# Three places for gate and up weights in a fixed order of experts, and two weight subtractions moved in the routing

## Chip, core and metric

One core of a Trainium2 chip runs the whole kernel. The metric is the device time of one execution in microseconds (us), median over runs.

## What is computed

One layer of a hybrid model on 1040 tokens of width 1024 (16 meta tokens and 1024 others): RMS norm, a projection into an S5 scan, an HGRN2 recurrence and a differential attention, an output projection, and then a mixture of experts in two levels. The change lies in the mixture of experts alone:

```
group_prob = softmax(t @ w_group + b_group)              # 4 groups, the best one is taken
ev, ei = top_k(in_group_logits, 2)                       # 2 of its 4 experts
ew = softmax(ev) * gp
for e in range(16):
    he = silu(t @ w_gate[e]) * (t @ w_up[e])             # 1024 -> 512
    y = y + gates[:, e:e+1] * (he @ w_down[e])           # 512 -> 1024
```

The last step is an RMS norm; the meta tokens are cut off. All is float32; the products run as split ones (high part and rest).

## The kernel before, in words

The kernel computes only the chosen pairs of token and expert. The routing (`dve_route`, `pe_route`) counts the tokens of each expert, sorts the 2048 pairs by expert and cuts them into blocks of 128 rows of one expert. How many blocks an expert has depends on the data, so the expert stage is a loop over pairs of blocks with a length read at run time (`blocks`). Experts come in their order 0 to 15.

For each block TensorE runs eight products for gate and up (chunks `gu` 0 to 7, 128 of the 1024 input columns each, both matrices side by side, 1024 columns wide) and four for down (`down` 0 to 3). A chunk's weights pass through a ring of four places: ScalarE casts the float32 chunk to its high part (`higher`, L2323), then VectorE or GpSimd subtracts it from the chunk, which gives the low part (VectorE at places 0 to 2 of four, L2375, GpSimd at place 3, L2220). A product is six matmuls (L2277): rows high by weights high, rows low by weights high, rows high by weights low. ScalarE may cast into a place as soon as TensorE has counted the chunk that lay there (`chunk_used`). So each block of 12 chunks has nine subtractions on VectorE and three on GpSimd.

The work of the engines in block b, in the order of their queues:

- TensorE: turn the hidden rows (L2302), gate and up products of block b+1, turn the token rows of b+2 (L2257), down products of b.
- ScalarE: registers of the block, casts of the 12 chunks (and the high part of the hidden rows, L2360, behind the fourth), SiLU of b+1 (L2332), high part of the token rows of b+2 (L2328).
- VectorE: registers, three subtractions, scaling of the last block's outputs (L2401), low part of the hidden rows (L2442), three subtractions, three subtractions, the product of the hidden layer (L2393), low part of the token rows (L2381).
- GpSimd: registers, gather of the rows of b+2 (L2204, L2207), subtraction, three columns copied (L2213 to L2215), subtraction, adding scatter of the outputs (L2247), subtraction.
- SP: loads of the weights.

The registers are read from tables in SBUF that VectorE wrote in the routing. `buffers` reads, with `value_load` (L2191), the number of the weight buffer (0 or 1) for block b and for block b+1. A `value_load` shows in the trace as a TENSOR_LOAD with some register operations behind it, in the queue of its engine.

The weights of an expert (gate and up 4 MB, down 2 MB) have two buffers. SP goes through the blocks: at each it reads six registers (expert, buffer, whether the expert is new, and three counts of `chunk_used` at which the two halves of gate and up and the down buffer are free) and issues five DMAs, which are skipped where the expert is not new. The next expert's gate and up weights can so be loaded once the last but one expert's are used. The first two experts are loaded ahead of the loop.

In the routing VectorE subtracts chunk 0 of the first block (`dve_weights_lower` with place 0) while TensorE counts, ahead of `rank_done`; chunks 1 and 2 come behind the row numbers of the gather (`slots_ready`). GpSimd subtracts chunk 3 ahead of its wait for these row numbers. L1975 is VectorE's product of one-hot rows and ranks, twice.

Of the kernel before, what the change touches and what calls it, by code (L numbers as in the profile page):

```python
# [13 lines left out]
F32 = mybir.dt.float32  # L14
F32R = mybir.dt.float32r
BF16 = mybir.dt.bfloat16
I32 = mybir.dt.int32
# [4 lines left out]
P = 128  # L22
# [28 lines left out]
C_COS = 976  # L51
# [7 lines left out]
MEM = 48432  # L59
# [4 lines left out]
SPLIT = 5 * D + RING * 2 * D  # L64

def constants():
# [22 lines left out]
    c[:, C_IOTAB:C_IOTAB + NB] = np.arange(NB)  # L90
    inv = (np.float32(1.0) / (np.float32(10000.0) ** (np.arange(0, 64, 2, dtype=np.float32) / np.float32(64)))).astype(np.float32)
# [19 lines left out]
def build(nc, a, out):  # L111
    ctx = ExitStack()
    with ctx:
# [11 lines left out]

        with (nc.sbuf_tensor("below_split", [P, NT * D], F32), nc.sbuf_tensor("split", [P, SPLIT], F32R) as split_tensor,
              nc.sbuf_tensor("below_weights", [P, O_C - NT * D - SPLIT], F32),
              nc.sbuf_tensor("weights", [P, 2 * 3 * D * FF // P], F32) as weights_tensor):
            split, weights = split_tensor, weights_tensor
        with (nc.sbuf_tensor("below_x", [P, O_X], F32), nc.sbuf_tensor("xsplit", [P, 2 * KD * L], F32R) as xsplit_tensor,  # L130
              nc.sbuf_tensor("wsplit", [P, 8 * HALF_W], F32R) as wsplit_tensor):
            xsplit, wsplit = xsplit_tensor, wsplit_tensor
# [8 lines left out]
        MLOE_T = split_at("mix_early_lower", MEM - 512, 512)  # L141
        WOL_T = [split_at("wo_lower%d" % k, O_C + 2 * KD * FF + 1024 * k, 1024) for k in range(KD)]
# [1736 lines left out]
        NEW, OLD, RUN, PRV, BUF, NHALF, NPR = take(NB), take(NB), take(NB), take(NB), take(NB), take(1), take(1)  # L1879
        PCMP = take(NB // 2)  # L1880
# [8 lines left out]
        eblk, ebuf, enew = (sml[:, o:o + NB].bitcast(I32) for o in (506, 570, 398))  # L1889
        efree2 = sml[:, 104:104 + NB].bitcast(I32)  # L1890
        efree, edown, npair = sml[:, 366:366 + NB].bitcast(I32), sml[:, 334:334 + NB].bitcast(I32), sml[:, 504:505].bitcast(I32)
# [36 lines left out]
        def dve_route(dve, link):  # L1928
# [35 lines left out]
            dve_weights_lower(dve, None, 0, "gu", 0, 0)  # L1964
# [3 lines left out]
            link(ts(BLK[:, 0:2], BLK[:, 0:2], 1.0, None, ALU.max))  # L1968
# [36 lines left out]
            for k in range(1, RING - 1):  # L2005
                dve_weights_lower(dve, None, k, "gu", k, 0)
# [4 lines left out]
            link(nc.vector.tensor_copy(eblk[:, :], EBF))  # L2011

            scan = nc.vector.tensor_tensor_scan
            link(nc.vector.memset(NEW[:, 0:1], 1.0))
            link(tt(NEW[:, 1:NB], EBF[:, 1:NB], EBF[:, 0:NB - 1], ALU.not_equal))
            link(ts(OLD, NEW, -1.0, 1.0, ALU.mult, ALU.add))
            link(tt(PRV, NEW, con[:, C_IOTAB:C_IOTAB + NB], ALU.mult))
            link(scan(RUN, OLD, PRV, 0.0, ALU.mult, ALU.add))
            link(nc.vector.memset(PRV[:, 0:1], 0.0))
            link(tt(PRV[:, 1:NB], NEW[:, 1:NB], RUN[:, 0:NB - 1], ALU.mult))  # L2020
            link(scan(BUF, OLD, PRV, 0.0, ALU.mult, ALU.add))
            link(ts(PRV, BUF, 12.0, 1.0, ALU.mult, ALU.add))
            link(ts(RUN, PRV, 9.0, None, ALU.min))
            link(stt(RUN, PRV, -8.0, RUN, ALU.add, ALU.max))
            link(nc.vector.tensor_copy(efree, RUN))
            link(ts(RUN, RUN, 4.0, None, ALU.add))
            link(nc.vector.tensor_copy(efree2, RUN))
            link(ts(BUF, BUF, 0.0, 12.0, ALU.is_gt, ALU.mult))
            link(tt(PRV, PRV, BUF, ALU.add))
            link(nc.vector.tensor_copy(edown, PRV))  # L2030
            link(tt(OLD, OLD, NEW, ALU.subtract))
            link(scan(BUF, OLD, NEW, 1.0, ALU.mult, ALU.add))
            link(nc.vector.tensor_copy(ebuf, BUF))
            dve_rows_lower(dve, 0, 0)
            link(stt(NEW, EBF, 1.5, NEW, ALU.is_gt, ALU.mult))
            link(nc.vector.tensor_copy(enew, NEW))
            link(ts(NHALF, CB[:, NE - 1:NE], 0.5, None, ALU.mult))
            link(tt(PCMP, NHALF.to_broadcast([P, NB // 2]), con[:, C_IOTAB:C_IOTAB + NB // 2], ALU.is_gt))
            link(red(NPR, PCMP, AX.X, ALU.add))
            link(ts(NPR, NPR, float(-(LEAST // 2)), None, ALU.add))  # L2040
            nc.vector.tensor_copy(npair, NPR).then_inc(tables_ready, 1)

        def dve_slot_hot(dve, link):
# [8 lines left out]
            link(nc.vector.tensor_copy(HOTW[:, :, 0], HOT))  # L2052
            for i in range(3):
# [22 lines left out]
        WGU = weights[:, 0:4 * KD * FF].rearrange("p (k i n) -> p k i n", i=2, n=FF)  # L2076
        WDN = weights[:, 4 * KD * FF:].rearrange("p (k n) -> p k n", n=D)
        oS = NT * D
# [7 lines left out]
        WH, WL = ([take_split(D) for _ in range(RING)] for _ in range(2))  # L2086
# [24 lines left out]
        def raw(kind, k, q):  # L2111
# [3 lines left out]
            if kind == "gu":  # L2115
                return WGU[:, bass.ds(q * KD + k, 1)].rearrange("p a i n -> p (a i n)")
# [38 lines left out]
        def sp_experts(sp):  # L2155
# [10 lines left out]
            sp.dma_start(WDN[:, 0:FF // P], a["w_down"][0].rearrange("(k p) n -> p k n", p=P)).then_inc(first_loaded, 16)  # L2166
            sp.wait_ge(xg_loaded[0], 16)
            sp.dma_start(WDN[:, FF // P:2 * FF // P], a["w_down"][1].rearrange("(k p) n -> p k n", p=P)).then_inc(wdn_loaded, 16)
            sp.wait_ge(first_loaded, 48)
            sp.wait_ge(tables_ready, 1)  # L2170

            def body(j, par, first, last):
                b = 2 * j + par
                e, q, new, free, free_second, free_down = (sp.value_load(tab[0:1, bass.ds(b, 1)], min_val=0, max_val=hi)
                                   for tab, hi in ((eblk, NE - 1), (ebuf, 1), (enew, 1), (efree, 12 * NB), (efree2, 12 * NB), (edown, 12 * NB + 12)))
                for half in range(2):
                    sp.wait_ge(w_loads[half], 32 * b + 32)
                    sp.wait_ge(chunk_used, (free, free_second)[half])
                    for i, w in enumerate(("w_gate", "w_up")):
                        sp.dma_start(WGU[:, bass.ds(q * KD + 4 * half, 4), i],  # L2180
                                     a[w][bass.ds(e, 1), 512 * half:512 * half + 512].rearrange("a (k p) n -> p (a k) n", p=P),
                                     cond=new).then_inc(w_loads[half], 16)
                sp.wait_ge(wdn_loaded, 16 * b + 16)
                sp.wait_ge(chunk_used, free_down)
                sp.dma_start(WDN[:, bass.ds(q * (FF // P), FF // P)], a["w_down"][bass.ds(e, 1)].rearrange("a (k p) n -> p (a k) n", p=P),
                             cond=new).then_inc(wdn_loaded, 16)

            return blocks(sp, body)

        def buffer_of(eng, b):  # L2190
# [432 lines left out]
```

## Time and profile before

| | us |
|---|---|
| median of 3 runs | 1196.14 |
| lowest and highest | 1190.55, 1201.69 |
| profiled execution, span | 1192.0 |
| TensorE busy | 1065.8 (89%) |
| VectorE busy | 843.0 (71%) |
| ScalarE busy | 638.6 (54%) |
| GpSimd busy | 487.2 (41%) |

The shares are means over a span with many stages. The expert loop fills the last third. In the rows a time is the start from the beginning of the span, then the duration, both in us; in brackets stands how long the engine was idle ahead of the instruction and what the profile takes to have ended that.

### The profile page before, as it was taken

The page shows a single profiled execution, that of the slowest core. Times are in us where ns is not written, and L with a number is a line of the kernel's source. Part 1 is how long each engine was busy: PE and PEld are TensorE (multiplying, and loading weights), DVE is VectorE, ACT ScalarE, POOL GpSimd, SP SyncE. Part 2 cuts the span into 40 slices and gives each one's busy share as a digit, 9 for nine tenths or more (in the row PEclk, how much of TensorE's full clock was granted, in tenths as well). Part 3 has the DMA queues.
Part 4 walks back from the last instruction along what each step waited for, and adds up shares of the span by engine and source line. Part 5 has one row for each costly group of instructions (what it writes and reads, how often), then busy time and mean ns, then how long its engine had stood idle before and what let it go on. Part 6 is the DMA issues. An engine that isn't in the chain of part 4 may idle for free. (4 is left out here: it accounts for less than half of the span.)

```text
span 1192.0 us, 22049 instructions
## 1 busy us (share of the span) xinstructions
PE 1065.8 (89%) x7126; PEld 888.2 (75%) x7126; DVE 843.0 (71%) x1234; ACT 638.6 (54%) x1008; POOL 487.2 (41%) x303
## 2 busy tenths in 40 slices
PE   4899998999969989999999648999999999999995
PEld 4898998889968646666667536878777887888873
DVE  5797857563357556555554497888887999899987
ACT  5522111166533456444443326778776887888854
POOL 1121211122000226111111114878775887999960
PEclk9999999999988989999999859999999999999988
DMA  7216434332033820011111774788999878877454
GB/s 266 80 48 73 118 95 127 102 114 71 21 72 80 319 71 1 19 54 53 54 66 59 280 267 159 238 257 305 322 379 371 275 266 286 258 266 229 103 160 161
DMA packets 89495, 194.97 MB, mean 164 GB/s; under 512 B 9265, under 2 KB 32049, under 8 KB 88769
## 3 DMA queue, kind: packets, MB, share of 16 engines
q1 hardware_dynamic: 82800, 169.91, 42.0%
q0 software_dynamic: 6624, 24.12, 8.5%
q8 instruction: 45, 0.74, 0.3%
q14 instruction: 26, 0.20, 0.1%
HBM read 220.60 MB, written 31.51 MB: 211 GB/s over the span
## 5 line engine op out<-in xcount | busy, mean ns | idle before, releaser
L2277 PE MATMUL ps<-split 128*128 128x512 f32 x1728 | 418.1, 398 | 15.8 <-DVE split L2375 8.1
L2277 PEld LDWEIGHTS ps<-split 128*128 128x128 f32 x1728 | 322.4, 190 | 93.3 <-DVE split L2375 12.8
L2323 ACT CAST split<-weights 128x1024 fp32r (+1 forms) x288 | 298.2, 1052 | 101.9 <-PE ps L2277 80.4
L2375 DVE TENSOR_TENSOR split<-weights,split 128x1024 fp32r<-128x1024 f32 x216 | 300.9, 1446 | 46.5 <-ACT split L2323 45.0
L480 PE MATMUL ps<-xsplit,wsplit 128*128 128x384 f32 (+2 forms) x1440 | 239.7, 324 | 4.0 <-POOL wsplit L252 4.0
L2220 POOL TENSOR_TENSOR split<-weights,split 128x1024 fp32r<-128x1024 f32 x72 | 205.0, 2847 | 91.4 <-ACT split L2323 90.4
L480 PEld LDWEIGHTS ps<-xsplit,wsplit 128*128 128x128 f32 x1440 | 226.2, 189 | 5.4 <-POOL wsplit L252 4.6
L252 POOL TENSOR_TENSOR wsplit<-mem,wsplit 128x1024 fp32r<-128x1024 f32 x22 | 57.1, 2597 | 247.7 <-ACT wsplit L335 247.7
L1605 DVE TENSOR_REDUCE sml<-ps 128x1 f32<-128x1040 f32 (+7 forms) x64 | 46.6, 769 | 61.6 <-PE ps L1785 61.6
L1722 ACT COPY mem<-ps 128x512 f32<-128x512 f32 (+3 forms) x48 | 21.4, 481 | 109.3 <-PE ps L1804 71.7
L1548 POOL TENSOR_TENSOR sml<-sml 128x4 f32<-128x4 f32 x8 | 8.1, 1015 | 156.2 <-DVE sml L1626 156.2
L335 ACT CAST wsplit<-mem 128x1024 fp32r<-128x1024 f32 x22 | 23.2, 1053 | 85.1 <-DMA mem<-in_w_in 85.1
L2247 POOL DMA_INDIRECT h_d<-par,sml x22 | 53.0, 2408 | 3.4 <-issue 3.0
L1661 ACT ACTIVATE mem<-ps,sml 128x1040 f32<-128x1040 f32 (+7 forms) x64 | 47.1, 736 | 0.0
L1810 PE MATMUL ps<-mem 128*128 128x128 f32 x288 | 39.3, 282 | 7.1 <-ACT mem L1722 7.1
L2207 POOL DMA_INDIRECT con<-xn_d,sml x24 | 37.7, 1571 | 19.3 <-POOL sml L2204 19.3
L1810 PEld LDWEIGHTS ps<-mem 128*128 128x128 f32 x288 | 34.7, 191 | 12.6 <-ACT mem L1722 12.2
L1785 PE MATMUL ps<-mem 64*128 64x400 f32 (+6 forms) x224 | 42.4, 493 | 0.0
L419 ACT COPY mem<-ps 128x384 f32<-128x384 f32 (+2 forms) x48 | 20.3, 451 | 40.9 <-PE ps L480 34.6
L2328 ACT CAST split<-ps 128x512 fp32r<-128x512 f32 x48 | 25.7, 589 | 17.8 <-PE ps L2257 17.8
L1026 POOL TENSOR_TENSOR sml<-sml 128x16 f32<-128x16 f32 x2 | 7.6, 3800 | 66.6 <-DVE sml L1231 66.6
L2401 DVE TENSOR_SCALAR par<-ps,sml 128x512 f32<-128x512 f32 x44 | 30.9, 744 | 5.1 <-DMA h_d<-par,sml 5.1
(434 smaller groups left out, 1631.1 us busy)
## 6 DMA issues: line engine op xcount, KB each, us to landing
weights<-in_w_down SPq DMA_DIRECT2D x26, 2048.0 KB, 15.9
weights<-in_w_gate SPq DMA_DIRECT2D x50, 1024.0 KB
weights<-in_w_up SPq DMA_DIRECT2D x50, 1024.0 KB
mem<-in_w_in SPq DMA_DIRECT2D x22, 512.0 KB, 4.4
mem<-in_x SPq DMA_DIRECT2D x10, 512.0 KB, 3.5
mem<-in_w_out SPq DMA_DIRECT2D x1, 4096.0 KB, 14.8
h_d<-mem SPq DMA_DIRECT2D x8, 512.0 KB, 2.6
xn_d<-mem SPq DMA_DIRECT2D x8, 512.0 KB, 2.6
```

The lines of the kernel that those rows point to most:

```text
L252: nc.gpsimd.tensor_tensor(WLO[i], RAW[i], WHI[i].bitcast(F32), ALU.subtract).then_inc(wlo_ready, 1)
L480: mm = nc.tensor.matmul(ps[:, n % 6, 0:hi - lo], w[slot_of(h)][:, k % 4, P * m:P * m + P], x[:, k, lo:hi], start=(k == 0 and p_ == 0), sto ...
L1605: nc.vector.tensor_reduce(NMX[:, 2 * (n % 2) + c:2 * (n % 2) + c + 1], logits(c)[:, KEY0:KEY0 + keys_of(n)], AX.X, ALU.max, negate=True).t ...
L1661: f(PR_[n % 2][:, c, 0:nk], logits(c)[:, KEY0:KEY0 + nk], ACT.Exp, bias=NMX[:, o:o + 1], accum_out=SUM[:, o:o + 1]).then_inc(exp_done, 1)
L1785: mm = nc.tensor.matmul(logits(c)[:, s:e], AQ[R, h, P * i:P * i + P], AK[R, h, s - lo:e - lo], start=(e != hi), stop=True, skip_group_chec ...
L1810: nc.tensor.matmul(b[:, 0:P], AT[n % 2][:, k], V[:, 1 + k, vc], start=(k == 0), stop=False)
L2207: pool.indirect_dma_start(XG[:, par], None, xn_d, bass.IndirectOffsetOnAxis(ap=ixc[:, par:par + 1], axis=0)).then_inc(xg_loaded[par], 16)
L2220: nc.gpsimd.tensor_tensor(WL[place % RING], raw(kind, k, q), WH[place % RING].bitcast(F32), ALU.subtract).then_inc(wl_pool, 1)
L2247: pool.indirect_dma_start(h1_d, bass.IndirectOffsetOnAxis(ap=sixc[:, 1 - par:2 - par], axis=0), YE, None, compute_op=ALU.add).then_inc(ye_ ...
L2277: mm = nc.tensor.matmul(ps[:, bank + h, :], x, w[place % RING][:, 512 * h:512 * h + 512], start=(k == 0 and p_ == 0), stop=(k == n - 1 and ...
L2323: nc.scalar.copy(WH[place % RING], raw(kind, k, q)).then_inc(wh_ready, 1)
L2375: nc.vector.tensor_tensor(WL[place % RING], raw(kind, k, q), WH[place % RING].bitcast(F32), ALU.subtract).then_inc(wl_dve, 1)
```

## The change

Gate and up weights get a third place. Expert e always uses place e mod 3 for gate and up and e mod 2 for down; the third place is the memory that held the routing's scratch (columns 0 to 8191). Each expert gets at least one block, so all 16 are loaded in order, without conditions: SP's code is written out for 16 experts and waits for the free counts in a table per expert. Twenty-odd table operations of VectorE go and a few come. `buffers` reads four registers: the expert of block b, from a constant table its down place, the expert of b+1, and from a constant table its place for gate and up. ScalarE's waits for loads count by expert. In the routing VectorE's subtraction of chunk 0 moves behind the row numbers, and GpSimd's first one behind the two gathers. The low part of the first token rows moves behind six of the operations of `dve_slot_hot`.

```diff
-            dve_weights_lower(dve, None, 0, "gu", 0, 0)
             dve.wait_ge(rank_done, 1)
...
-            link(ts(BLK[:, 0:2], BLK[:, 0:2], 1.0, None, ALU.max))
+            link(ts(BLK, BLK, 1.0, None, ALU.max))
...
-            for k in range(1, RING - 1):
+            for k in range(RING - 1):
                 dve_weights_lower(dve, None, k, "gu", k, 0)
...
-            link(nc.vector.tensor_copy(eblk[:, :], EBF))
...
-            dve_rows_lower(dve, 0, 0)
-            link(stt(NEW, EBF, 1.5, NEW, ALU.is_gt, ALU.mult))
...
+            link(nc.vector.tensor_copy(etab, EBF))
+            link(tt(PCMP, CB[:, NE - 1:NE].to_broadcast([P, (NB - LEAST) // 2]), con[:, C_IOTAB + LEAST:C_IOTAB + NB:2], ALU.is_gt))
             link(red(NPR, PCMP, AX.X, ALU.add))
+            link(nc.vector.tensor_copy(npair, NPR))
+            link(ts(CB, CB, 12.0, float(gu_used(-1) - KD // 2), ALU.mult, ALU.add))
+            nc.vector.tensor_copy(half_free, CB).then_inc(tables_ready, 1)
...
             link(nc.vector.tensor_copy(HOTW[:, :, 0], HOT))
+            dve_rows_lower(dve, 0, 0)
...
-            def body(j, par, first, last):
-                b = 2 * j + par
-                e, q, new, free, free_second, free_down = (sp.value_load(tab[0:1, bass.ds(b, 1)], min_val=0, max_val=hi)
...
+            sp.wait_ge(slots_ready, 2)
+            sp_gate_up(sp, 2, None)
+            free = sp_half_free(sp, 0)
+            for e in range(2, NE):
+                if e + 1 < NE:
+                    free_next = sp_half_free(sp, e - 1)
+                    sp_gate_up(sp, e + 1, free)
+                sp_down(sp, e, free)
+                free = free_next
...
-            q = buffer_of(eng, b)
-            return q, (buffer_of(eng, b + 1) if has(par, last, 1) else None)
+            e = expert_of(eng, b)
+            q = eng.value_load(dn_at[0:1, bass.ds(e, 1)], min_val=0, max_val=1)
+            if not has(par, last, 1):
+                return q, None, e, None
+            e_next = expert_of(eng, b + 1)
+            return q, eng.value_load(gu_at[0:1, bass.ds(e_next, 1)], min_val=0, max_val=max(GU_AT) // UNIT), e, e_next
...
-            lower(None, RING - 1, "gu", RING - 1, 0)
             pool.wait_ge(slots_ready, 1)
             gather(0, 0)
             gather(1, 1)
+            lower(None, RING - 1, "gu", RING - 1, 0)
             lower(None, 2 * RING - 1, "gu", 2 * RING - 1, 0)
...
-                        act.wait_ge(w_loads[k // 4], 32 * b + 96)
+                        act.wait_ge(w_loads[k // 4], 32 * e_next + 32)
...
-                        act.wait_ge(wdn_loaded, 16 * b + 32)
+                        act.wait_ge(wdn_loaded, 16 * e + 16)
```

## Rows read from the trace of the kernel before

**Rows 1.** The page's first line.

```profile
span 1192.0 us, 22049 instructions
```

**Rows 2.** Chain that ended last, in order of time: start, us, what.

```profile
739.64 0.87 PE ps L2257 x8
...
831.22 0.87 PE ps L2257 x8
...
848.96 0.87 PE ps L2257 x8
...
927.69 0.87 PE ps L2257 x8
...
981.30 0.88 PE ps L2257 x8
...
1002.43 0.87 PE ps L2257 x8
...
1127.13 0.87 PE ps L2257 x8
```

**Rows 3.** Timeline at 861, then a stretch's busy times, clock, DMA share, GB/s.

```profile
861.16 5.86 ACT L2323 CAST split<-weights 128x1024 fp32r x6 [3.70 <-DMA weights<-in_w_up]
...
868.90:888.60 19.70, 18.57 (x86) 14.51 (x85) 16.11 (x16) 13.79 (x16) 12.89 (x10) 1.00 1.04 374
```

**Rows 4.** Timeline of VectorE over one undisturbed block.

```profile
1058.62 1.28 DVE L2381 TENSOR_TENSOR split<-ps,split 128x512 fp32r<-128x512 f32 x2
1061.21 3.50 DVE L2375 TENSOR_TENSOR split<-weights,split 128x1024 fp32r<-128x1024 f32 x3 [1.32 <-ACT split L2323]
...
1066.54 3.79 DVE L2375 TENSOR_TENSOR split<-weights,split 128x1024 fp32r<-128x1024 f32 x3
1070.73 5.35 DVE L2375 TENSOR_TENSOR split<-weights,split 128x1024 fp32r<-128x1024 f32 x3 [0.40 <-ACT split L2323]
...
1079.11 1.23 DVE L2375 TENSOR_TENSOR split<-weights,split 128x1024 fp32r<-128x1024 f32 x1 [1.24 <-ACT split L2323]
```

**Rows 5.** Line L2191 from 1058.7 to 1061, VectorE: ns min/median/max, first and last start.

```profile
L2191 DVEq TENSOR_LOAD <-sml x2: 309/719/1129, 1058.8 to 1060.4; - x2
```

**Rows 6.** Timelines of TensorE, ScalarE and GpSimd in the same block.

```profile
1061.84 0.60 PE L2302 MATMUL ps<-con,mem 128*128 128x128 f32 x4
...
1058.56 2.00 ACT L2323 CAST split<-weights 128x1024 fp32r x2 [0.20 <-issue]
...
1063.54 3.44 POOL L2220 TENSOR_TENSOR split<-weights,split 128x1024 fp32r<-128x1024 f32 x1 [0.22 <-ACT split L2323]
```

**Rows 7.** Timeline of the routing.

```profile
685.53 1.22 DVE L2375 TENSOR_TENSOR split<-weights,split 128x1024 fp32r<-128x1024 f32 x1 [0.35 <-ACT split L2323]
...
688.49 0.29 DVE L1975 TENSOR_TENSOR mem<-mem 128x128 f32<-128x128 f32 x1
688.60 2.38 POOL L2220 TENSOR_TENSOR split<-weights,split 128x1024 fp32r<-128x1024 f32 x1 [11.91 <-ACT split L2323]
...
689.14 1.99 DVE L1975 TENSOR_TENSOR mem<-mem 128x128 f32<-128x128 f32 x1
```

**Rows 8.** Timeline of a disturbed block and the next one's start.

```profile
987.02 5.71 DVE L2375 TENSOR_TENSOR split<-weights,split 128x1024 fp32r<-128x1024 f32 x3 [1.35 <-ACT split L2323]
...
987.50 0.60 PE L2302 MATMUL ps<-con,mem 128*128 128x128 f32 x4
...
989.20 2.44 POOL L2220 TENSOR_TENSOR split<-weights,split 128x1024 fp32r<-128x1024 f32 x1
...
1006.84 3.50 DVE L2375 TENSOR_TENSOR split<-weights,split 128x1024 fp32r<-128x1024 f32 x3 [0.73 <-ACT split L2323]
...
1008.63 0.60 PE L2302 MATMUL ps<-con,mem 128*128 128x128 f32 x4
```

**Rows 9.** Timeline of SP's queue: first and last down load in the loop.

```profile
746.23 0.38 SPq L2185 DMA_DIRECT2D weights<-in_w_down  x1
...
1098.04 0.38 SPq L2185 DMA_DIRECT2D weights<-in_w_down  x1
```

More of the change, by code:

```diff
@@ L2085, in build @@
         HH, HLO = (take_split(FF).rearrange("p (k q) -> p k q", k=FF // P) for _ in range(2))
-        WH, WL = ([take_split(D) for _ in range(RING)] for _ in range(2))
+        WH, WL = ([v[:, r * D:r * D + D] for r in range(RING)] for v in (WHIGH_T, WLOW_T))
+        assert oS == O_RING
+        take_split(2 * RING * D)
         SG, HE = take(FF), take(FF)
@@ L2166, in sp_experts @@
             sp.dma_start(WDN[:, 0:FF // P], a["w_down"][0].rearrange("(k p) n -> p k n", p=P)).then_inc(first_loaded, 16)
+            for half in range(2):
+                sp.sem_inc(w_loads[half], 32)
             sp.wait_ge(xg_loaded[0], 16)
-            sp.dma_start(WDN[:, FF // P:2 * FF // P], a["w_down"][1].rearrange("(k p) n -> p k n", p=P)).then_inc(wdn_loaded, 16)
             sp.wait_ge(first_loaded, 48)
+            sp.sem_inc(wdn_loaded, 16)
+            sp_down(sp, 1)
             sp.wait_ge(tables_ready, 1)
-            def body(j, par, first, last):
-                b = 2 * j + par
-                e, q, new, free, free_second, free_down = (sp.value_load(tab[0:1, bass.ds(b, 1)], min_val=0, max_val=hi)
[L2175 to L2186, printed above, removed]
@@ new lines, in sp_experts, with sp_half_free, sp_gate_up @@
+            pairs = sp.value_load(npair[0:1, 0:1], min_val=0, max_val=(NB - LEAST) // 2) + LEAST // 2
+            return pairs
+        def sp_half_free(sp, e):
+            return sp.value_load(half_free[0:1, e:e + 1], min_val=12 + gu_used(-1) - KD // 2, max_val=12 * NB)
+        def sp_gate_up(sp, e, free):
+            for half in range(2):
+                sp.wait_ge(w_loads[half], 32 * e)
+                if free is not None:
+                    if e == 3:
+                        sp.wait_ge(chunk_used, gu_used(0))
+                    sp.wait_ge(chunk_used, free + KD // 2 * half)
+                at = GU_AT[e % 3] + 4 * half * 2 * FF
+                place = gate_up[:, at:at + 4 * 2 * FF].rearrange("p (k i n) -> p k i n", i=2, n=FF)
+                for i, w in enumerate(("w_gate", "w_up")):
+                    sp.dma_start(place[:, :, i], a[w][e, 512 * half:512 * half + 512].rearrange("(k p) n -> p k n", p=P)).then_inc(w_loads[half], 16)
@@ L2230, in body @@
                 b = 2 * j + par
-                q, q_next = buffers(pool, b, par, last)
+                q, q_next, _, _ = buffers(pool, b, par, last)
                 if par and last:
@@ L2433, in body @@
                 b = 2 * j + par
-                q, q_next = buffers(dve, b, par, last)
+                q, q_next, _, _ = buffers(dve, b, par, last)
                 for place, (kind, k) in enumerate(chunks(not has(par, last, 1))):
```

66 lines of the change are left out of this document (27 added, 39 removed).

## The prediction

> **What bounds the kernel now.** I read the slices of the span first, then the chain of waits over the expert stage, then one block of each engine's timeline. The span is 1192.0 us [rows 1]; the median of the three runs is 1196.1, so what I work out against the span is added to 1196.1 for the forecast. In the chain the start of each block's turning of token rows (L2257) is a clock: 21 blocks pass from 739.64 to 1127.13, that is 387.5 us, 18.45 each, while an undisturbed one takes 848.96 - 831.22 = 17.74 [rows 2]. So TensorE is the bound and 387.5 - 21 x 17.74 = 15 us are stalls. Their two sources matter here.
>
> One is late weights. Over the four blocks from 848.96 to 927.69 the chain shows 78.73 us, 7.8 more than 4 x 17.74 [rows 2]. There ScalarE waits 3.70 us for the second half of gate and up, with the DMA engines full (share 1.04, 374 GB/s) [rows 3].
>
> The other is VectorE. It looks 71% busy, but in the loop it has almost no room. From first subtraction to first subtraction of the next block are 1079.11 - 1061.21 = 17.90 us [rows 4]. Idle for want of data is 0.40; the second group of three subtractions takes 3.79 and the third 5.35, where 3.50 is the undisturbed time [rows 4], so 0.29 + 1.85 are waits for GpSimd. What is left is VectorE's own need: 17.90 - 0.40 - 2.14 = 15.36 us. The 1.32 us ahead of the first subtraction are in that need: they are not a wait for ScalarE, whose cast of it had started 2.65 us earlier [rows 6], but the register loads of `buffers` (L2191). The load of the second register ends at 1060.4 + 0.31 = 1060.7, the first at 1058.8 + 1.13 = 1059.9 [rows 5]; the subtraction starts 0.5 us later.
>
> **The change, part by part.** (a) The register loads. `buffers` had two per block on ScalarE, VectorE and GpSimd; it now has four (expert, place of down, next expert, place of its gate and up), two of them at an address that another load brings. On VectorE the distance of the two ends above is 0.8 us at the row's rounding; taken as 0.73 each (ends of loads 1 and 2 and the 0.5 us behind them must fit in the 1.31 us between 1059.90 and 1061.21 [rows 4]), two more cost 1.46 us. Bounds: 0.31 each if the rest overlaps, 0.8 each. They stand behind the row subtraction and ahead of the first weight subtraction, and nothing covers them. VectorE's need becomes 15.36 + 1.46 = 16.82 us.
>
> The Trainium skill (DMA: Bandwidth & Descriptors, Latency and other measured facts) gives a tensor_load a floor of about 600 ns. The row shows 309 ns for the load itself, about 0.73 with the register work behind it; by the page's figure two loads would be 1.2 us, an estimate, and the forecast below 5 us lower.
>
> On ScalarE two more loads come between the row copies and cast 0. The fourth cast, on which GpSimd's subtraction waits, waits itself for TensorE's last down product; I let it slip by 0 to 0.5 us. On GpSimd the loads run under its own subtraction. SP loses six loads per block, where it idles: nothing.
>
 VectorE's third subtraction starts 2 x 1.14 = 2.28 us after its first, which now starts at 1061.21, G - 0.63: so at G + 1.65, 0.05 us ahead of GpSimd, which then waits in the shade of work on PSUM. With 0.15 us less it goes wrong, and the trace has that block: subtractions start at 987.02, G - 0.48 (its G is 987.50), GpSimd issues at 989.20, the three take 5.71 instead of 3.50, and the block takes 1002.43 - 981.30 = 21.13 us, 3.4 more [rows 2, 8].
>
> The Trainium skill (SBUF — State Buffer, Who interferes with whom) tells the same port as an exclusive lock held for a whole instruction, for a VectorE operation with two SBUF inputs against a GpSimd one that reads SBUF; it would have the one that issues first go first. Here a queued VectorE subtraction loses to GpSimd's at the border, which makes the change dearer than issue order would.
>
> With 1.46 us more the first subtraction of a steady block starts at G + 0.83, so GpSimd gets in. After a block that lost time VectorE has gained some lead: 1006.84 against 1008.63 is G - 1.79 [rows 8], plus 1.46 is G - 0.33. The border is G - 0.58, or G - 0.08 if ScalarE's fourth cast slips 0.5: undecided. I take every second block.
>
> (c) The sum of the loop. GpSimd's middle subtraction always falls among VectorE's: 16.82 + 2.38 = 19.2 us is the least a block can take. With GpSimd's first one in between too: 21.6. Every second: 20.4. Over 21 blocks 403, 454 and 428 us against 387.5: +16, +66, +41 us. I take +41.
>
> (d) Three places and SP's order. Gate and up of an expert can start one expert earlier, which can bring back at most the 7.8 us; but at 19.2 us and more per block the weights are no longer late at all, so this gain lies inside the sum. One expert is 6.29 MB, 16.8 us at 374 GB/s. SP now waits for the second slots_ready ahead of expert 2, because the third place lies on the routing's scratch; that is the end of VectorE's slot tables, about 725, and the weights are wanted some 17 us later: nothing. Giving each expert at least one block costs nothing either: of SP's 24 down loads in the loop 14 are carried out (the first at 746.23, the last at 1098.04 [rows 9]) and 10 skipped, and 14 with the two loaded ahead are all 16 experts, so the blocks stay 24.
>
> (e) Routing. VectorE's product L1975 takes 1.99 us where its twin takes 0.29, while GpSimd's first subtraction runs [rows 7]; moved behind the gathers it gives back 1.70 us on the path to the row numbers. VectorE's first subtraction (1.22 us [rows 7]) leaves the path too, but TensorE's counting lies under most of it: 0 to 1.2, I take 0.4. Some twenty table operations of about 0.2 us vanish later, under the gather and the first products, so they count nothing; GpSimd's moved subtraction may hold up VectorE once there. Together -2.1. The first loop block, where VectorE is late already, gets the register loads as well: 0 to +3.4 (the block of rows 8), I take +2. These cancel.
>
> Sum: 1192.0 + 41 = 1233 for the profiled execution, 1196.1 + 41 = 1237 us for the median.
>
> **Rivals.** 1. GpSimd gets in between in every block: +66, 1262 us. For it: G - 0.33 lies past the border if ScalarE's cast does not slip. 2. It never does, for its own issue slips with ScalarE and with its gather: the least need, +16, 1212 us. 3. The loads cost VectorE only 0.31 each: need 15.36 + 0.62 + 2.38 = 18.4, 386 us for the loop, 1194 us: no change. Against it: the 1.31 us gap. 4. The other side, faster: the added loads are hidden on VectorE, under the row subtraction, so that the first weight subtraction stays ahead of G - 0.58. Then only the gains stand: 7.8 of late weights and 2.1 of routing, 1186 us. For it: in the blocks from 862 to 925 VectorE's subtractions waited for weights, not for registers. It decides as soon as the delay stays under 0.05 us in a steady block. 5. The change doesn't do what it says: the third place is free earlier, but the DMA engines are full just where weights are late, so the 7.8 us stay; this takes the gain of 4 away, 1194 us.
>
> **Chances.** My case 0.40 (its own range 1222 to 1250), rival 1 0.14, rival 2 0.16, rivals 3 and 5 together 0.12, rival 4 0.18. About 1% is what a measurement of this kernel can tell from no change. Faster by over 1% (below 1184) is only the better half of rival 4 and what it may gain on top, from the other stalls of the loop: 0.13. Within 1%: the rest of 4, 3 and 5: 0.17. Slower: 0.70. The range from 1190 to 1265 leaves out rival 4 and a little above rival 1.
>
> **What would show it.** Four TENSOR_LOADs per block on VectorE (about 94 in all instead of 47) and an idle time of about 2.7 us instead of 1.3 ahead of the first subtraction; groups of three subtractions of about 5.7 us as the first of a block in half of the blocks; 20 us and more from turning to turning, with stalls behind VectorE's subtractions and none behind weights. L1975 twice at 0.29 and the row numbers 2 us earlier would show (e). I am wrong if the distance of the blocks stays below 18.5 us: then the register loads are hidden, or GpSimd gives way.

## The result, and the profile after

| | before | after |
|---|---|---|
| median, us | 1194.34 | 1234.43 |
| lowest and highest | 1190.55, 1201.69 | 1232.47, 1240.96 |
| profiled execution, span | 1192.0 | 1234.2 |

The ratio of the medians, from four runs of each side by side, is 1.0334, with a 95% interval of 1.0302 to 1.0366. The forecast was 1237 us. The top of the page of the changed kernel, with the line of what moved to and from the device memory:

```profile
span 1234.2 us, 21639 instructions
## 1 busy us (share of the span) xinstructions
PE 1083.8 (88%) x7126; PEld 891.5 (72%) x7126; DVE 869.9 (70%) x1212; ACT 634.5 (51%) x1008; POOL 463.5 (38%) x303
...
HBM read 157.70 MB, written 31.51 MB: 153 GB/s over the span
## 4 chain that ended last, share of the span: by engine, by line
PE 20%; DVE 11%; issue 5%; ACT 4%; ACTq 2%; POOL 2%; DVEq 1%; DMA 1%; POOLq 0%; SPq 0%
```

The busy shares hardly tell that anything happened; the chain does, where VectorE (DVE) now holds 11% of the span. The clock of the blocks, the turning of the token rows (L2257 before, L2268 now), in the chain over the expert stage:

```profile
745.63 0.87 PE ps L2268 x8
...
785.65 0.88 PE ps L2268 x8
...
823.46 0.87 PE ps L2268 x8
...
863.26 0.87 PE ps L2268 x8
...
1007.83 0.87 PE ps L2268 x8
1029.36 0.87 PE ps L2268 x8
```

Two blocks pass in 40.02, 37.81 and 39.80 us, where 2 x 17.74 was the undisturbed time [rows 2]; one of the long ones takes 1029.36 - 1007.83 = 21.53 us. Over the 21 blocks of the forecast the turnings of the timeline (the last at 1169.74) are 1169.74 - 745.47 = 424.3 us apart, 20.2 each, against 387.5 [rows 2]. (The chain enters the first of these turnings 0.16 us after it starts.)

Where the 42.2 us between the two profiled executions lie, stretch by stretch from the timelines:

| stretch | before | after | difference |
|---|---|---|---|
| start to VectorE's first routing operation (L1948, now L1955), code unchanged | 679.02 | 681.97 | +2.95 |
| from there to the row numbers (L2002, now L2008) | 19.26 | 17.39 | -1.87 |
| row numbers to the first turning | 6.43 | 6.40 | 0.0 |
| block 0 | 16.16 | 18.92 | +2.76 |
| block 1, the first in the loop | 18.61 | 20.79 | +2.18 |
| 21 blocks | 387.48 | 424.27 | +36.8 |
| rest | 65.05 | 64.44 | -0.6 |

The first line is no effect of the change: over the 14 executions that were profiled in this study the same operation starts between 677.44 and 687.65 us, with the same code ahead of it each time.

Now two blocks of VectorE's timeline, beside rows 4 and 8:

```profile
1094.51 3.50 DVE L2386 TENSOR_TENSOR weights_lower<-gate_up,weights_higher 128x1024 fp32r<-128x1024 f32 x3 [2.46 <-ACT weights_higher L2334]
...
1099.84 3.79 DVE L2386 TENSOR_TENSOR weights_lower<-gate_up,weights_higher 128x1024 fp32r<-128x1024 f32 x3
1103.88 5.50 DVE L2386 TENSOR_TENSOR weights_lower<-weights,weights_higher 128x1024 fp32r<-128x1024 f32 x3 [0.25 <-ACT weights_higher L2334]
...
1113.73 5.72 DVE L2386 TENSOR_TENSOR weights_lower<-gate_up,weights_higher 128x1024 fp32r<-128x1024 f32 x3 [2.54 <-ACT weights_higher L2334]
...
1121.29 5.69 DVE L2386 TENSOR_TENSOR weights_lower<-gate_up,weights_higher 128x1024 fp32r<-128x1024 f32 x3
```

From GpSimd's and TensorE's timelines of the same stretch:

```profile
1097.23 3.05 POOL L2231 TENSOR_TENSOR weights_lower<-gate_up,weights_higher 128x1024 fp32r<-128x1024 f32 x1 [2.00 <-ACT weights_higher L2334]
...
1115.97 2.40 POOL L2231 TENSOR_TENSOR weights_lower<-gate_up,weights_higher 128x1024 fp32r<-128x1024 f32 x1 [1.67 <-ACT weights_higher L2334]
```

```profile
1094.55 0.60 PE L2313 MATMUL ps<-con,mem 128*128 128x128 f32 x4
...
1113.01 0.60 PE L2313 MATMUL ps<-con,mem 128*128 128x128 f32 x4
...
1115.01 0.73 PE L2288 MATMUL ps<-weights_lower,split 128*128 128x512 f32 x2 [0.47 <-DVE weights_lower L2386]
...
1119.51 0.74 PE L2288 MATMUL ps<-weights_lower,split 128*128 128x512 f32 x2 [1.50 <-DVE weights_lower L2386]
```

The idle time ahead of the first subtraction is 2.46 and 2.54 us where it was 1.32 [rows 4]: the register loads. (Over the whole loop it is 1.50 to 2.89; the part on the prediction comes back to that.) The first block's group takes 3.50 us, the next one's 5.72: there GpSimd's subtraction (1115.97) lies among them, the next group takes 5.69 as well, and TensorE stands still for the low parts. From first to first subtraction the block of 1094.51 takes 1113.73 - 1094.51 = 19.22 us, with 0.25 of idle time for data. The groups that begin a block take 5.7 us in 12 of 23 blocks; before it were 2.

### The profile page after: what moved, and what is told of

The parts are those of the page before. It is cut to its first block and busy times, and to the rows that moved or that the text cites. A ratio compares the mean times of both kernels' runs of the same rounds, so it can differ in the third digit from the quotient of the medians.

```text
span 1234.2 us, 21639 instructions
## 1 busy us (share of the span) xinstructions
PE 1083.8 (88%) x7126; PEld 891.5 (72%) x7126; DVE 869.9 (70%) x1212; ACT 634.5 (51%) x1008; POOL 463.5 (38%) x303
## 2 busy tenths in 40 slices
DMA packets 89495, 195.00 MB, mean 158 GB/s; under 512 B 9264, under 2 KB 32048, under 8 KB 88768
## 3 DMA queue, kind: packets, MB, share of 16 engines
HBM read 157.70 MB, written 31.51 MB: 153 GB/s over the span
## 5 line engine op out<-in xcount | busy, mean ns | idle before, releaser
L2288 PE MATMUL ps<-weights_higher,split 128*128 128x512 f32 x1152 | 319.7, 400 | 6.5 <-DVE split L2453 2.9
L2386 DVE TENSOR_TENSOR weights_lower<-gate_up,weights_higher 128x1024 fp32r<-128x1024 f32 x144 | 222.0, 1593 | 56.2 <-ACT weights_higher L2334 56.1
L2288 PEld LDWEIGHTS ps<-weights_higher,split 128*128 128x128 f32 x1152 | 216.4, 191 | 52.7 <-issue 4.9
L2334 ACT CAST weights_higher<-gate_up 128x1024 fp32r (+1 forms) x192 | 193.7, 1048 | 92.6 <-PE ps L2288 69.1
L2288 PE MATMUL ps<-weights_lower,split 128*128 128x512 f32 x576 | 188.1, 408 | 37.4 <-DVE weights_lower L2386 35.7
L2231 POOL TENSOR_TENSOR weights_lower<-gate_up,weights_higher 128x1024 fp32r<-128x1024 f32 x48 | 128.5, 2677 | 101.7 <-ACT weights_higher L2334 101.7
L2288 PEld LDWEIGHTS ps<-weights_lower,split 128*128 128x128 f32 x576 | 104.6, 191 | 83.3 <-DVE weights_lower L2386 53.8
L2334 ACT CAST weights_higher<-weights 128x1024 fp32r x96 | 100.9, 1051 | 55.9 <-PE ps L2288 53.9
L2386 DVE TENSOR_TENSOR weights_lower<-weights,weights_higher 128x1024 fp32r<-128x1024 f32 x72 | 107.6, 1542 | 5.5 <-ACT weights_higher L2334 5.5
L2231 POOL TENSOR_TENSOR weights_lower<-weights,weights_higher 128x1024 fp32r<-128x1024 f32 x24 | 67.9, 2829 | 28.2 <-ACT weights_higher L2334 27.8
```

Of the source, the lines that this page charges most:

```text
L2231: nc.gpsimd.tensor_tensor(WL[place % RING], raw(kind, k, q), WH[place % RING].bitcast(F32), ALU.subtract).then_inc(wl_pool, 1)
L2288: mm = nc.tensor.matmul(ps[:, bank + h, :], x, w[place % RING][:, 512 * h:512 * h + 512], start=(k == 0 and p_ == 0), stop=(k == n - 1 and ...
L2334: nc.scalar.copy(WH[place % RING], raw(kind, k, q)).then_inc(wh_ready, 1)
L2386: nc.vector.tensor_tensor(WL[place % RING], raw(kind, k, q), WH[place % RING].bitcast(F32), ALU.subtract).then_inc(wl_dve, 1)
```

## The experiments

Two theories at the start. The first: the register loads on VectorE are the cost, through the port that it shares with GpSimd. Its rival: what the new code does elsewhere is the cost (loads on ScalarE and GpSimd, the order of the experts, the moved subtractions). "Loop" below is the 21 blocks, from the turnings in each timeline.

**1. Loads alone, by engine.** The kernel before, with further calls of `buffer_of` whose value nobody uses. `b_dve2`:

```diff
             q = buffer_of(eng, b)
+            if eng is nc.vector:
+                for _ in range(2):
+                    buffer_of(eng, b)
```

`b_dve1` has `range(1)`, `b_actpool2` has `range(2)` and `if eng is not nc.vector`, so both on ScalarE and GpSimd.

> The kernel before, with two register loads more per block on VectorE alone (the same table entry read again); nothing else is changed. Theory (late VectorE): its need per block becomes 15.36 + 1.46 = 16.82 us, with GpSimd's middle subtraction 19.2, and GpSimd's first one gets in between. ScalarE's fourth cast does not slip here, so the border stays at G - 0.58 and a block after a lossy one (G - 0.33) is past it too: between every second block (20.4 us, +41) and every block (21.6, +66), that is 1235 to 1260 us. Rival (the places, their order and the loads' new order make the loss of the changed kernel): 1194 us as before, at most 2 us more.

> The kernel before, with one register load more per block on VectorE. Theory (late VectorE with a border): need 15.36 + 0.73 + 2.38 = 18.5 us; the first subtraction stands at G + 0.1 in a steady block, past the border, and at G - 1.06 after a lossy one, not past: every second block, 19.7 us, +26, 1220 us. Rival 1 (cost is in step with the loads, without a border): half of what two loads cost. Rival 2 (loads don't matter): 1194 us.

> The kernel before, with two register loads more per block on ScalarE and on GpSimd, none on VectorE. Theory: ScalarE's first casts of a block slip by up to 1.1 us and GpSimd's loads run under its own subtraction; VectorE's first subtraction finds its cast ready in time in most blocks: 1192 to 1198 us. A later GpSimd can even spare the lossy block at 981. Rival (any engine's loads count): as much as the two on VectorE.

| | ratio (interval) | median, us | loop, us | first groups over 5 us |
|---|---|---|---|---|
| two on VectorE | 1.0348 (1.0306 to 1.0390) | 1237.2 | 431.8 | 15 of 23 |
| one on VectorE | 1.0191 (1.0146 to 1.0236) | 1219.6 | 413.9 | 10 of 23 |
| two on ScalarE and on GpSimd | 1.0006 (0.9981 to 1.0031) | 1195.3 | 390.1 | 0 of 23 |

Two loads on VectorE, nothing else, cost the old kernel what the whole change costs. Even one costs 26 us of loop, 413.9 / 21 = 19.7 us a block, as expected. The same loads on the two other engines cost nothing that can be measured: GpSimd stays behind VectorE's group, by 0.67 us or more in each of 22 blocks of the loop (from the start of VectorE's third subtraction, its first one's plus 2.28 us, to the start of GpSimd's). The rival falls as far as the loads go. Timelines of VectorE, GpSimd and TensorE in `b_dve2`, in turn (its line numbers are 3 higher than before):

```profile
874.47 5.70 DVE L2378 TENSOR_TENSOR split<-weights,split 128x1024 fp32r<-128x1024 f32 x3 [2.01 <-ACT split L2326]
...
1060.92 5.69 DVE L2378 TENSOR_TENSOR split<-weights,split 128x1024 fp32r<-128x1024 f32 x3 [2.56 <-issue]
...
1081.94 3.50 DVE L2378 TENSOR_TENSOR split<-weights,split 128x1024 fp32r<-128x1024 f32 x3 [1.95 <-ACT split L2326]
```

```profile
876.69 2.41 POOL L2223 TENSOR_TENSOR split<-weights,split 128x1024 fp32r<-128x1024 f32 x1 [2.00 <-ACT split L2326]
...
1084.21 3.50 POOL L2223 TENSOR_TENSOR split<-weights,split 128x1024 fp32r<-128x1024 f32 x1 [1.99 <-ACT split L2326]
```

```profile
874.98 0.60 PE L2305 MATMUL ps<-con,mem 128*128 128x128 f32 x4
...
1060.17 0.60 PE L2305 MATMUL ps<-con,mem 128*128 128x128 f32 x4
...
1082.51 0.60 PE L2305 MATMUL ps<-con,mem 128*128 128x128 f32 x4
```

These show the border. With the turning of the hidden rows as G: the group at 1081.94 is G - 0.57 and takes 3.50 us; the one at 874.47 is G - 0.51 and takes 5.70. GpSimd issues at G + 1.70 or G + 1.71 in both. So 0.06 us decide over 2.2 us of VectorE. The prediction had put the border at G - 0.58.

The same sum can be made for every block of the loop: the start of GpSimd's subtraction, less that of VectorE's first one, less 2.28. Over the 14 traces of this study there are 309 such blocks. In the 52 whose first group takes over 5 us it is -0.03 us or less, in the 257 others -0.02 or more. So this one distance sorts them all, in the kernel before, the changed one and every variant.

The Trainium skill (SBUF — State Buffer, Who interferes with whom) has issue order decide who holds the port. At 874.47 VectorE's three subtractions were ready one behind another, and GpSimd's, issued at 876.69 while the second still ran, came ahead of the third; the rows agree with an exclusive hold for a whole instruction, and the turn goes to GpSimd at the border between two.

**2. The two moves in the routing alone**, in the kernel before: both (`b_bothmove`), GpSimd's (`b_poolmove`), VectorE's (`b_dvemove`); the last two were each executed once, so their totals say little and their traces are what counts. The edit of `b_bothmove`; the two others have their half of it:

```diff
-            dve_weights_lower(dve, None, 0, "gu", 0, 0)
             dve.wait_ge(rank_done, 1)
...
-            for k in range(1, RING - 1):
+            for k in range(RING - 1):
                 dve_weights_lower(dve, None, k, "gu", k, 0)
...
-            lower(None, RING - 1, "gu", RING - 1, 0)
             pool.wait_ge(slots_ready, 1)
             gather(0, 0)
             gather(1, 1)
+            lower(None, RING - 1, "gu", RING - 1, 0)
```

> The kernel before with only the two moves of the routing: GpSimd's first subtraction behind the gathers, VectorE's first one behind the row numbers. What the traces show: row numbers 1.9 us earlier (17.4 us from L1955 of the changed kernel to the row numbers, 19.3 before), but GpSimd's subtraction then holds up a table operation of VectorE for 2.7 us, so the low part of the first token rows is late and the first block longer by up to 2.8 us. Theory (both count): 1194 to 1196 us. Rival (the prediction's step e, only the gain counts): 1192 us.

> The kernel before with only GpSimd's first subtraction behind the gathers. One look, for the trace: L1975 twice at 0.29, so from LG to the row numbers 17.6 us instead of 19.3; the moved subtraction holds up a table operation of VectorE by 2 to 3 us, block 0 longer than 16.2 by 1 to 3 us. If the row numbers do not come earlier, the stretched L1975 was not GpSimd's doing.

> The kernel before with only VectorE's first subtraction behind the row numbers. One look: row numbers 0.2 to 0.4 us earlier than 19.3 us after LG (TensorE's count covers the rest), and 1.1 us more of VectorE's work behind them, under the gather: block 0 at 16.2 us. The rival of the prediction's step: 1.2 us earlier.

| | to the row numbers | block 0 | loop | median, us |
|---|---|---|---|---|
| before | 19.26 | 16.16 | 387.5 | 1194 to 1196 |
| both | 17.39 | 19.90 | 390.3 | 1198.3, ratio 1.0034 (1.0005 to 1.0063) |
| GpSimd's | 17.54 | 19.50 | 387.7 | 1199.8 (one) |
| VectorE's | 19.20 | 18.08 | 390.4 | 1201.9 (one) |

GpSimd's move gives the 1.7 us back as worked out. VectorE's gives 0.06, not 0.4: in its timeline VectorE now waits where its subtraction was.

```profile
690.82 0.29 DVE L1965 TENSOR_TENSOR mem<-ps,con 128x128 f32<-128x128 f32 x1 [1.09 <-PE ps L1905]
...
693.52 2.12 DVE L1974 TENSOR_TENSOR mem<-mem 128x128 f32<-128x128 f32 x1
```

The 1.09 us are a wait for TensorE's counting, which so had covered nearly all of the 1.2 us. (The 2.12 us are the product that GpSimd's subtraction, not moved here, still holds up.) And each move makes block 0 longer, by 3.3 and 1.9 us, where the expectation for VectorE's had been none. The low part of the first token rows starts 2.80 us after the first turning in the kernel before, 5.41 with GpSimd's move and 3.91 with VectorE's. Together they win 1.87 us and lose 3.74 in block 0, more than the 2.8 expected: they don't pay.

**3. What block 0 waits for.** Rows of the changed kernel, VectorE, GpSimd and TensorE in turn:

```profile
704.86 2.90 DVE L2016 TENSOR_SCALAR mem<-mem 128x32 f32<-128x32 f32 x1
...
710.40 1.29 DVE L2392 TENSOR_TENSOR split<-ps,split 128x512 fp32r<-128x512 f32 x2
```

```profile
704.37 0.97 POOL L2218 DMA_INDIRECT con<-xn_d,sml  x1 [0.82 <-POOL sml L2215]
705.36 2.36 POOL L2231 TENSOR_TENSOR weights_lower<-gate_up,weights_higher 128x1024 fp32r<-128x1024 f32 x1
```

```profile
711.74 2.93 PE L2288 MATMUL ps<-weights_higher,split 128*128 128x512 f32 x6 [1.27 <-DVE split L2392]
```

An operation on 32 columns takes 2.90 us, up to the end of GpSimd's moved subtraction; before, it takes 0.18. The low part of the token rows (L2392) stands behind it and the table operations, and TensorE waits 1.27 us for it. In `a_earlyx`, the changed kernel, that low part comes ahead of the table operations:

```diff
             link(ts(EBF, EBF, float(NE - 1), None, ALU.min))
+            dve_rows_lower(dve, 0, 0)
             link(nc.vector.tensor_copy(etab, EBF))
...
-            dve_rows_lower(dve, 0, 0)
```

> The changed kernel, with the low part of the first token rows (L2392) moved ahead of the table operations again. Theory (block 0 of the changed kernel is 2.8 us longer because this is late, behind the operation that GpSimd's moved subtraction holds up): block 0 takes 16.2 to 17 us instead of 18.9, 2 to 2.7 us faster than the changed kernel, 1232 us. Rival (the longer block 0 comes from the register loads or the loads of weights): 1234.5 us, block 0 at 18.9.

Measured: 1230.9 us, ratio 1.0305 (1.0269 to 1.0340) to before; block 0 15.45 us instead of 18.92, the loop 421.4. The operation on 32 columns takes 2.90 us there as well, so it is not the hold-up alone that costs but that the rows' low part stands so far behind it. How much it costs varies: with this part of the code unchanged block 0 takes 18.92 us in the changed kernel, 17.49 in `a_lazy` and 17.89 in `a_lazy_both` (both below).

**4. The cure for the loop.** VectorE needs the place of the down weights only for the seventh of its nine subtractions in a block, so this register can be loaded between two queued subtractions instead of ahead of the first. `a_lazy` does this in the changed kernel, which keeps its four loads:

```diff
-                q, q_next, _, _ = buffers(dve, b, par, last)
...
+                q_next = dve.value_load(gu_at[0:1, bass.ds(expert_of(dve, b + 1), 1)], min_val=0, max_val=max(GU_AT) // UNIT) if more else None
...
+                    if more and place == RING + 1:
+                        e = expert_of(dve, b)
+                    if more and place == RING + 2:
+                        q = dve.value_load(dn_at[0:1, bass.ds(e, 1)], min_val=0, max_val=1)
```

`b_lazy` does it to the kernel before, whose two loads become one ahead and one between:

```diff
-                q, q_next = buffers(dve, b, par, last)
...
+                q_next = buffer_of(dve, b + 1) if more else None
...
+                    if more and place == RING + 1:
+                        q = buffer_of(dve, b)
```

> The changed kernel, with all four register loads per block on every engine, but on VectorE two of them (the expert of the block and its down place) moved behind the fourth and fifth subtraction of the block, where its queue runs ahead of the work; the place of down is first needed at the seventh. Theory (it is the place of the loads, ahead of the first subtraction, not their number): VectorE's need is back near 15.4 us and the first subtraction near G - 0.6; what stays is the gain of the third place (7.8 us of late weights at most), the later fourth cast of ScalarE (border at G - 0.1 instead of G - 0.58), which spares lossy blocks, and block 0's loss of 2.8 against 1.9 gained in the routing: 1182 to 1192 us. Rival (the number of loads, or the third place and its order, cost): above 1220 us.

> The kernel before, with the same two register loads per block, but on VectorE the one of the down place moved behind the fourth subtraction. Theory: the first subtraction comes 0.7 us earlier, at G - 1.3 in a steady block, so GpSimd never gets in between: no block like the one at 981 (3.4 us), fewer of the small stalls of 0.1 to 0.4 us at the end of the loop: 3 to 8 us faster, 1187 to 1192 us; the late weights stay. Rival (before stood just inside the border, earlier is no use): 1195 us.

Measured: `a_lazy` 1191.3 us, ratio 0.9966 (0.9940 to 0.9991) to before, loop 384.8, no first group over 5 us. The same four loads, half of them in another place of the queue, and 43 us are gone. `b_lazy` 1187.1 us, ratio 0.9929 (0.9907 to 0.9951), loop 383.1: before could have had this too. Its late weights stay (four blocks in a row at 18.9 to 20.4 us).

**5. What remains, and ScalarE.** `a_best` aimed at the sum of all: a table per block for VectorE and GpSimd (twelve more operations in the routing, so that no load needs another's result), one load ahead of VectorE's first subtraction, and the early rows of `a_earlyx`. Its `buffers`:

```diff
...
+            if eng is not nc.scalar:
+                q = eng.value_load(dtab[0:1, bass.ds(b, 1)], min_val=0, max_val=1)
+                return q, (eng.value_load(gtab[0:1, bass.ds(b + 1, 1)], min_val=0, max_val=max(GU_AT) // UNIT) if has(par, last, 1) else None), None, None
...
```

> Three places with all of it put right: VectorE and GpSimd read the places of gate and up and of down from tables per block that the routing makes (twelve small operations more, one load instead of two for each place), VectorE's load for down stands behind the fourth subtraction, so one load is left ahead of the first one, and the low part of the first token rows comes ahead of the tables. Theory: VectorE's need is 14.6 us and no block is lossy; late weights cost nothing: the loop takes 21 x 17.74 = 372.5 to 378 us instead of 387.5, the routing gives 1.9, block 0 is back at 16 to 17: 1178 to 1185 us. Rival (third place brings nothing where the DMA engines are full): like the kernel before with its own load moved, about 1188.

It missed: 1192.4 us, ratio 0.9973 (0.9942 to 1.0004), loop 386.3. The timeline of its ScalarE, and the chain in the same stretch, say why:

```profile
1095.75 1.07 ACT L2356 CAST split<-ps 128x512 fp32r<-128x512 f32 x2
1099.43 3.90 ACT L2351 CAST weights_higher<-gate_up 128x1024 fp32r x4 [2.61 <-PE ps L2305]
```

```profile
1096.66 1.07 ACTq L2212
...
1098.06 0.71 ACTq L2224
```

With VectorE relieved, ScalarE's own four loads are late next: its first cast waits 2.61 us, put down to TensorE, but what the chain runs through are the loads (ACTq). So their turn: two of ScalarE's four go between its casts as well, in `a_lazy_both` (on `a_lazy`) and `a_best2` (on `a_best`, with its own tables in place of `gu_at` and `dn_at`):

```diff
-                q, q_next, e, e_next = buffers(act, b, par, last)
...
+                e_next = expert_of(act, b + 1) if more else None
...
+                    if more and place == RING + 1:
+                        e = expert_of(act, b)
+                    if more and place == RING + 2:
+                        q = act.value_load(dn_at[0:1, bass.ds(e, 1)], min_val=0, max_val=1)
```

> As the kernel with VectorE's two loads moved, and ScalarE's two for the block's own expert and down place moved behind its fifth and sixth cast as well; four loads on each engine as in the changed kernel. In the profile of that kernel the end of the loop still has blocks of 18.2 to 19.9 us, where ScalarE's casts begin 2.6 us late behind four loads (one of them 1.07 us). Theory: ScalarE is what is late next; with two loads ahead of its first cast these blocks go back to 17.7: loop 375 to 379 instead of 384.8, total 1182 to 1187 us. Rival (something else holds these blocks, the scatter or GpSimd): 1191 us.

> As the kernel with tables per block, one load ahead of VectorE's first subtraction and the early row part, with ScalarE's loads moved as well (two ahead of its first cast, two behind its fifth and sixth). Theory: no lossy block and no late weights: loop 373 to 377 us, routing 1.9 gained, block 0 at 16 to 18: 1179 to 1185 us, below the kernel before with its own load moved (1187). Rival: 1187 or more, as the third place only trades one wait for another.

Measured: `a_lazy_both` 1180.9 us, ratio 0.9877 (0.9839 to 0.9915), loop 373.4; `a_best2` **1175.8 us, ratio 0.9829 (0.9793 to 0.9865)**, loop 372.1. Both beat the kernel before and the changed one. The chain of `a_best2`, first and last of the turnings in it (22 of them):

```profile
745.72 0.87 PE ps L2285 x8
763.44 0.88 PE ps L2285 x8
...
1100.12 0.87 PE ps L2285 x8
1117.84 0.87 PE ps L2285 x8
```

(1117.84 - 745.72) / 21 = 17.72 us a block: TensorE's own time, with no stall left in the loop. Block 0 is still long in it, 18.54 us, and 18.44 in `a_best` against 15.45 in `a_earlyx`, though all three have the early rows. In `a_best` the next weight subtraction behind the table operations starts at 719.23, 34.44 us after the first routing operation (684.79), in `a_earlyx` at 719.37, 31.72 after its own (687.65): the twelve new operations stand ahead of it. GpSimd's subtraction then gets in between, and these three take 5.67 us in `a_best` for 3.49 in `a_earlyx`. `a_lazy_both` with early rows and without these tables was not run.

## Why the prediction was right, and where it missed

- **(a) Two more loads on VectorE, +1.46 us of need.** The price of a load was right: 94 TENSOR_LOADs instead of 47 are in VectorE's queue, and where nothing else runs they start 0.7 us apart, for the 0.73 taken. VectorE's row subtraction and the loads of the block of 1113.73 (the four start at 1109.6, 1111.5, 1112.2 and 1112.9; the row of L2198 has the first and the third):

```profile
1109.91 1.28 DVE L2392 TENSOR_TENSOR split<-ps,split 128x512 fp32r<-128x512 f32 x2
```

```profile
L2198 DVEq TENSOR_LOAD <-sml x2: 304/888/1473, 1109.6 to 1112.2; - x2
...
L2203 DVEq TENSOR_LOAD <-con x1: 299/299/299, 1111.5 to 1111.5; - x1
...
L2207 DVEq TENSOR_LOAD <-con x1: 299/299/299, 1112.9 to 1112.9; - x1
```

  What was off is "nothing covers them". The first load lies under the row subtraction: here it ends at 1109.6 + 1.47 = 1111.1, 0.1 us ahead of that one's end (1111.19), in rows 4 and 5 some 0.05 behind it. So the idle time grew by 1.14 to 1.22 us and not by 1.46. In some blocks two loads are covered, at 866.0 and 866.8 for instance, and the idle time is 1.51:

```profile
866.35 1.28 DVE L2392 TENSOR_TENSOR split<-ps,split 128x512 fp32r<-128x512 f32 x2
869.13 5.72 DVE L2386 TENSOR_TENSOR weights_lower<-gate_up,weights_higher 128x1024 fp32r<-128x1024 f32 x3 [1.51 <-ACT weights_higher L2334]
```

  The Trainium skill (DMA: Bandwidth & Descriptors, Latency and other measured facts) gives a tensor_load a floor of about 600 ns; the distance of 0.7 us agrees with it, though the load's own record has a median of 309 ns:

```profile
L2198 DVEq TENSOR_LOAD <-sml x47: 297/309/1473, 728.4 to 1190.5; - x47
```

- **(b) The port decides, at a border of G - 0.58.** Borne out to 0.06 us in `b_dve2`. In the changed kernel the border moves from block to block, as ScalarE's fourth cast slips by more than the 0.5 us at most that the prediction gave it: GpSimd issues at G + 1.76 to G + 3.33 instead of G + 1.70. In the block of 1094.51 it issues at 1097.23, G + 2.68, so a group that starts at G - 0.04 still takes 3.50 us. That slip spares some blocks, 12 first groups are hit where the two loads alone have 15, and so the changed kernel loses less in the loop (424.3) than they do (431.8).
- **(c) Every second block, +41.** It came to +36.8: 20.2 us a block for 20.4. 12 of 23 first groups are hit. From first to first subtraction a block of the 21 that is hit takes 21.2 to 21.9 us, for the 21.6 worked out; the others take 18.2 to 19.4, where 19.2 was to be the least, since in some of them more of the loads is covered than (a) allowed. That half of the blocks are hit was a choice between two cases that the prediction itself called undecided, made with a slip of ScalarE's that proved too small: the mechanism is as forecast, but its share of one half is in part luck. `b_dve2`, where 15 of 23 are hit, comes to 20.6.
- **(d) Third place worth at most 7.8 us, and swallowed.** Swallowed it is: the four waits of over 3.6 us for `in_w_up` of the kernel before (one is in rows 3) are gone, the longest is now 1.78, and the loop got no shorter for it. Its size was put too low. With late registers out of the way loops are 373.4 and 372.1 with three places (`a_lazy_both`, `a_best2`) and 383.1 with two (`b_lazy`): 9.7 and 10.9 us. Rival 5 so falls. The conditions around SP's loads went together with the second place, and no run has one without the other; but in the stretch of the late weights, from 791 to 915, the kernel before skips no load, so they are not likely to be what made them late.
- **(e) Routing -2.1, first loop block +2, and the rest nothing.** Here a step failed. The routing came to -1.87: 1.7 for GpSimd's subtraction, but 0.06 in place of 0.4 for VectorE's. The first loop block came to +2.18. But "they count nothing", said of the table operations under the gather and the first products, was wrong: VectorE's and GpSimd's moved subtractions and the place of the rows' low part made block 0 2.76 us longer. The prediction named GpSimd's holding up of VectorE "once there" and gave it no price; by rows it is 2.7 us (2.90 for an operation that takes 0.18 before), and on the path as long as the rows' low part stands behind it.
- **Rivals.** 1 (every block) and 2 (never) are both refuted by the count of 12 in 23. 3 (0.31 a load) falls with the loads 0.7 us apart. 4 (loads hidden, faster) falls for this change; but it is what `a_lazy` brings about by hand, and the rival's 1186 us are near `b_lazy`'s 1187 and above `a_lazy_both`'s 1181.

Against the profiled execution 1233 was forecast and 1234.2 came: 4.2 us less in the loop, 2.8 more in block 0, 0.3 more from routing and first loop block, 2.95 from ahead of the changed code, 0.6 less at the end. The median came out 2.6 us below 1237, because the profiled execution of the kernel before lay 4.1 us under the median of its three runs and that of the changed kernel only 0.2 under its own. So the closeness of the total is in part luck, a cancelling of these.

## What to carry over

A register load at the head of a block's work is paid by the engine whose queue it is (0.7 us each here, less what still runs beside it), and more than once if that engine shares a port; put it near where the value is first needed, between instructions that lie queued anyway. Before a loop gets more of them, compare the lead of one engine over the other at their shared port: here the lead was 0.05 us, and one more load cost 26 us over the loop. Then do the same for the next engine: the gain of the third weight place showed only when ScalarE too was no longer late.

## What was not expected of the hardware

- **Skipped loads seem to be read.** The changed kernel has as many DMA packets as before (89495, with 195.00 MB for 194.97) but reads less from the device memory. The page's line for the kernel before:

```profile
HBM read 220.60 MB, written 31.51 MB: 211 GB/s over the span
```

  The difference to 157.70 is 62.90 MB, which is 10 x 6.29 MB: the ten experts' loads that before issues as conditional and skips. The skipped ones show no packets, but the reading counter seems to have their bytes. All eight traces of kernels with the conditional loads have 220.60, all six of those without them 157.70. No run had the conditions alone changed, so that this is their doing is argued from the sum.
- **GpSimd comes in at the border** between two VectorE instructions that were both ready, and not at the end of VectorE's queue (`b_dve2`, 874.47 and 876.69). Nothing in the row shows it as a wait: the three subtractions are only longer together, 5.7 us for 3.5.
- **An operation with one input of 32 columns can be held up while GpSimd works** as one with two inputs can: 2.90 us for 0.18 (L2016). Its record starts 0.5 us ahead of the subtraction's (705.36), while GpSimd still works on the gather's descriptors (704.37), and ends with it; which of the two held it is not separated. In the kernel before one such operation (703.43, L2016 there) takes 0.29 us and ends with the descriptors' record (702.75 + 0.97 = 703.72), which would leave the rest to the subtraction.
- **A register load is sometimes four times as long**: the row of L2198 above has a longest one of 1473 ns beside its median of 309. On VectorE, from the second block of the loop of the kernel before on, 12 take 0.8 us and more; each is the first of its block, and ends between 0.16 us ahead of the end of the row subtraction and 0.31 behind it. In `a_best` two of those on ScalarE, 1.07 and 0.71 us, make the stall, and they end 0.9 and 1.9 us behind its row copies. What makes them long stays open.
